# Moving the residual's scale and shift of two layer norms from VectorE to GpSimd

### What is the reference?

```python
def layer_norm(x, g, b):
    mu, var = mean(x), mean((x - mu) ** 2)
    return (x - mu) * rsqrt(var + LN_EPS) * g + b

def second_block(x, ...):
    h = layer_norm(x, ln_in_g, ln_in_b)
    for l in range(2):
        mix = token_mix(h, ...[l])          # pooling, a 31-tap conv, sparse attention with top-64
        h = layer_norm(ALPHA * h + mix, ln1_g[l], ln1_b[l])
        ffn = conv_ffn(h, ...[l])
        h = layer_norm(ALPHA * h + ffn, ln2_g[l], ln2_b[l])
    return h
```

### What was edited?

GpSimd makes the scale and shift of the residual for the norm ahead of each mix as well. It issues them at the place of the norm, as soon as the last transpose of x is done, ahead of its work in the mix; VectorE's two operations are gone. The order of the gains' landing is waited for as before, and ScalarE's wait for the residual in the mix stays.

```diff
@@ -1434,16 +1434,22 @@
                         step(j, bass.ds(i * (3 * T) + j * T, T), j, i)
                 step(0, slice(21 * T, 22 * T), 21)
 
-            def residual(l):
-
-                pool.wait_ge(pe_done, items["ln1_g_2", "ln1_b_2", KT * l][3].done)
-                pool.wait_ge(gains_landed["Z"], 32 * (l + 1))
-                g, b = (gains["Z"][:, z, :].unsqueeze(1).to_broadcast([P, NT, D]) for z in range(2))
+            n_residual = [0]
+
+            def residual(tag, where, landed_now):
+
+                x = items[tag][3]
+                pool.wait_ge(pe_done, x.done)
+                pool.wait_ge(gains_landed[where], landed_now)
+                g, b = (gains[where][:, z, :].unsqueeze(1).to_broadcast([P, NT, D]) for z in range(2))
                 gp.tensor_tensor(x_t[:], x_t[:], g, ALU.mult).then_inc(residual_scaled, 1)
-                pool.wait_ge(residual_scaled, l + 1)
+                n_residual[0] += 1
+                pool.wait_ge(residual_scaled, n_residual[0])
                 gp.tensor_tensor(x_t[:], x_t[:], b, ALU.add).then_inc(residual_ready, 1)
 
             for kind, arg in phases():
+                if kind == "ln" and arg[0] != "ln1_g_2":
+                    residual(arg, "sq", 48 if arg[0] == "ln_in_g_2" else 48 + 32 * (arg[2] // KT + 1))
                 if kind == "B":
                     seen_b += 1
                     pool.wait_ge(kr_ready, seen_b)
@@ -1465,12 +1471,10 @@
                     split_hidden()
                     tiles_before += FT
                     if kind == "ffn2":
-                        residual(arg)
+                        residual(("ln1_g_2", "ln1_b_2", KT * arg), "Z", 32 * (arg + 1))
                 if kind == "mix":
 
                     l = arg
-                    if l:
-                        pool.wait_ge(residual_ready, 2 * l)
                     gp.memset(conv_h[:, :, 0:PADW], 0.0)
                     x = items["m", l]["conv_g"]
                     pool.wait_ge(bank_free[x.bank], x.free)
@@ -2677,13 +2681,7 @@
                     link(v_.tensor_tensor(mixed[64:128, 1, :], pool_w4[64:128, 1, PADW:], inv_cnt[64:128, 1, :], ALU.mult))
                     v_.tensor_tensor(mixed[:], mixed[:], pool_u[:, :, PADW:], ALU.subtract).then_inc(mixed_ready, 1)
 
-                for u in us[0:2]:
-                    refill(u)
-                dve.wait_ge(gains_landed["sq"], 48 + 32 * l)
-                g, b = (gains["sq"][:, z, :].unsqueeze(1).to_broadcast([P, NT, D]) for z in range(2))
-                link(v_.tensor_tensor(x_t[:], x_t[:], g, ALU.mult))
-                v_.tensor_tensor(x_t[:], x_t[:], b, ALU.add).then_inc(residual_ready, 1)
-                for u in us[2:4]:
+                for u in us[0:4]:
                     refill(u)
                 dsts = (kidT.unsqueeze(1), qiT[:, 0:2, :], qiT[:, 2:4, :], kdT, qD[:, 0:2, :], qD[:, 2:4, :])
                 for n, (x, r, dst) in enumerate(zip(it["qk"], it["rot"], dsts)):
```

### What did one profiled run look like?

The page is one execution under the profiler, slowest core; times in us unless marked ns, Lnnn a source line. Parts: engine busy times, 40 slices in busy tenths (PEclk is TensorE's granted clock), DMA queues, the critical chain, the costliest instruction groups (busy, mean ns, idle before and its releaser), DMA issues.

```text
span 2364.8 us, 43372 instructions
## 1 busy us (share of the span) xinstructions
PE 2242.5 (95%) x17246; PEld 2125.4 (90%) x17246; DVE 1566.6 (66%) x2065; ACT 1123.3 (48%) x1447; POOL 373.8 (16%) x452
## 2 busy tenths in 40 slices
PE   8999998999999999999999999978999999888998
PEld 7899998799999999999989997978789888867996
DVE  6865547655467766654686554868677768767775
ACT  5653345544355554443555334535355453344553
POOL 0012100022000000120300210660011219200221
PEclk9999998999999999999999999988999999989999
DMA  6356642366544444565534665524357554425663
GB/s 206 122 150 187 195 144 89 100 166 188 186 153 146 148 156 147 157 192 181 172 126 121 187 217 169 153 89 160 98 161 196 203 148 132 148 72 159 181 211 107
DMA packets 432650, 367.81 MB, mean 156 GB/s; under 512 B 20732, under 2 KB 404352, under 8 KB 432520
## 3 DMA queue, kind: packets, MB, share of 16 engines
q1 hardware_dynamic: 430744, 364.56, 50.6%
q0 software_dynamic: 1264, 0.71, 0.1%
q10 hardware_dynamic: 512, 0.72, 0.1%
HBM read 364.89 MB, written 1.05 MB: 155 GB/s over the span
## 4 chain that ended last, share of the span: by engine, by line
PE 79%; DVE 9%; POOL 7%; ACT 3%; issue 2%; DMA 0%; SPq 0%; ACTq 0%; DVEq 0%; POOLq 0%
PE bank L512 70%; POOL hT L1487 3%; POOL Z L1489 3%; DVE weights_lo L2065 3%; PE bank L543 1%; PE bank L908 1%; ACT weights_hi L1525 1%; PE bank L1103 1%; PE bank L1135 1%; PE bank L821 1%; PE bank L922 1%; PE bank L1116 1%; POOL Z L1485 1%; PE bank L845 1%; PE bank L799 0%
## 5 line engine op out<-in xcount | busy, mean ns | idle before, releaser
L2065 DVE TENSOR_TENSOR weights_lo<-weights,weights_hi 128x2048 fp32r<-128x2048 f32 x343 | 802.8, 2342 | 440.1 <-ACT weights_hi L1525 437.5
L512 PE MATMUL bank<-h_hi,weights_hi 128*128 128x256 f32 x3520 | 1005.4, 286 | 28.5 <-DVE weights_lo L2065 17.7
L512 PE MATMUL bank<-h_lo,weights_hi 128*128 128x256 f32 x3520 | 993.8, 282 | 0.0
L512 PE MATMUL bank<-h_hi,weights_lo 128*128 128x256 f32 x3520 | 993.0, 282 | 0.0
L1525 ACT CAST weights_hi<-weights 128x2048 fp32r<-128x2048 f32 x343 | 654.4, 1908 | 527.1 <-PE bank L512 518.7
L512 PEld LDWEIGHTS bank<-h_hi,weights_hi 128*128 128x128 f32 x3520 | 673.8, 191 | 39.4 <-issue 32.5
L512 PEld LDWEIGHTS bank<-h_lo,weights_hi 128*128 128x128 f32 x3520 | 673.9, 191 | 1.5 <-issue 1.4
L512 PEld LDWEIGHTS bank<-h_hi,weights_lo 128*128 128x128 f32 x3520 | 673.3, 191 | 0.0
L1425 POOL CAST hid_hi<-hT 128x256 f32 (+1 forms) x132 | 52.4, 397 | 1517.4 <-DVE hT L2568 1098.9
L512 PE MATMUL bank<-hid_hi,weights_hi 128*128 (+1 forms) x528 | 147.4, 279 | 0.0
L512 PE MATMUL bank<-hid_lo,weights_hi 128*128 (+1 forms) x528 | 147.4, 279 | 0.0
(11 more groups left out here) (368 smaller groups left out, 3126.6 us busy)
## 6 DMA issues: line engine op xcount, KB each, us to landing
weights<-in_f_w_gu SPq DMA_DIRECT2D x176, 512.0 KB, 5.0
weights<-in_f_w_out SPq DMA_DIRECT2D x88, 512.0 KB, 4.3
weights<-in_w_up SPq DMA_DIRECT2D x88, 512.0 KB, 4.8
weights<-in_w_in SPq DMA_DIRECT2D x82, 512.0 KB, 4.5
weights<-in_c_w_qkv SPq DMA_DIRECT2D x72, 512.0 KB, 4.5
weights<-in_a_w_qkv SPq DMA_DIRECT2D x48, 512.0 KB, 4.6
weights<-in_w_down SPq DMA_DIRECT2D x44, 512.0 KB, 4.4
weights<-in_a_w_o SPq DMA_DIRECT2D x16, 512.0 KB, 4.2
```

The costliest lines, as they stand in the source:

```text
L512: mm = nc.tensor.matmul(out, x, y, start=(first and n == 0), stop=(last and n == 2), skip_group_check=True)
L2065: v_.tensor_tensor(w_lo[slot][:], raw[slot][:], w_hi[slot][:].bitcast(F32), ALU.subtract).then_inc(lo_ready, 1)
```

### How fast was the old version?

| what | value |
|---|---|
| time, median of 3 runs | 2364.77 us (2364.4 to 2366.6) |
| profiled execution: its time, its span | 2366.6 us, 2364.8 us |
| busy share of the span: PE, DVE, ACT, POOL | 95%, 66%, 48%, 16% |
| POOL's conv taps L1487, L1489 and L1485 in the chain that ended last | 3%, 3%, 1% of the span |
| one low part of a unit, DVE L2065 | 2342 ns mean, 343 times |

### What was predicted before the run?

The prediction took each mix to be bound by the chain from the norm's first h_lo through 144 matmuls to GpSimd's taps; 2 x (8.9 - 2.3) = 13.2 us slower gives 2378 us, 8 in 10 between 2370 and 2385.

### Faster or slower?

New time over old: 1.0059, so slower.

The changed kernel takes 2378.35 us, the median of 4 runs (2375.1 to 2380.83), against 2365.16 us before (4 runs, 2364.4 to 2366.6). The ratio is 1.0059, with a 95% interval of 1.0045 to 1.0074: 14 us slower, at least 10.6 us and at most 17.5 us. The profiled executions have spans of 2375.4 us and 2364.8 us.

The account below looks back on a forecast made before the run.

Parts of the forecast that it names:

- the two engines exclude each other for whole instructions: GpSimd's 128x2048 operations and VectorE's SBUF-to-SBUF tensor_tensor exclude each other; before, three low parts took 14.81 us together beside them.
- The sizes of the waits: At each mix's start, GpSimd's multiply holds up one h_lo about 4.4 us, its add the next about 4 us.
- What reaches TensorE, and the lower clock: TensorE's first tiles wait the full 8.4 us per mix; matmuls at the lower clock after idling add about 0.5 us.
- What is given back: GpSimd's first convolution tap, 6.71 us, is no longer held up by VectorE's residual add: 2.3 us off each mix.
- VectorE's own time there is slack: In each mix TensorE's start and the length of GpSimd's taps count; VectorE's own time is not on the path.
- nothing is made up later: TensorE has weights at hand, so no part of the delay in the mixes is recovered afterwards.
- The prediction's strongest other way: h_lo slips past GpSimd unhindered, only the shorter taps remain: 2360 us; chance of faster by over 0.2% was 0.06.

### Why was the prediction right, and where its sizes were off?

The prediction was 2378 us; the kernel took 2378.35 us, 14.0 us more than before (10.6 to 17.5 us), where 13.2 us had been forecast.

**Main cause.** GpSimd's multiply and add of 128x2048, moved to where the transposes end, each ran for 4.5 us with one of VectorE's h_lo waiting for its end (an h_lo is the subtraction that gives the low part of one 128x256 tile of the normed h), just where TensorE needs h_lo to start the mix. An h_lo takes 0.41 us; two in the first mix took 4.43 and 4.29 us, two in the second 4.13 and 4.28 us. Three runs isolate this. With both GpSimd operations kept but started only behind the eight h_lo, the kernel took 2364.65 us, a ratio of 0.9988 to the kernel before against 1.0059 for the change; with only the add put back behind them, 2369.51 us (1.0018); with both left in place but cut into sixteen operations of 128x256, 2363.24 us (0.9989). So neither GpSimd's doing the work nor its doing it at that moment costs the time, but long instructions at that moment, two in each mix. Between the change and the run with both behind the h_lo lie 0.71% of 2365 us, 16.8 us, over four held-up h_lo about 4.2 us each.

**That the two engines exclude each other for whole instructions: right.** The prediction read it from the end of the stage ahead of the second mix in the trace before, where three low parts of weight units beside GpSimd's multiply and add took 14.81 us in place of about 6.9 us. The new traces show the same from both sides: the h_lo ended 0.28 us behind GpSimd's instruction, and with only the add put back, where the first h_lo got through in 0.41 us, it was GpSimd's multiply that took 4.83 us instead of 4.50 us. The Trainium skill, "SBUF — State Buffer", section "Who interferes with whom", says that a VectorE instruction with two SBUF inputs contends with a GpSimd instruction that reads SBUF, and that the later of the two waits until the other is done. The traces agree: h_lo, with both inputs in SBUF, waited up to 4.0 us, while the gain and bias that reads PSUM kept its 0.53 us with GpSimd's add running.

**The sizes of the waits: right, a little high.** The prediction took 4.4 us for one h_lo and 4 us for the next, 8.4 us per mix. The records show 4.0 and 3.9 us more than a free h_lo in the first mix, 3.7 and 3.9 us in the second.

**What reaches TensorE, and the lower clock: near on average, wrong for each mix.** The prediction let the whole 8.4 us reach TensorE and added 0.5 us for matmuls at the lower clock, 8.9 us in each mix. The convolution, which waits for those matmuls, started 7.2 us late in the first mix and 8.8 us late in the second, counted from the norm ahead of it. In the first mix TensorE's first tiles already ran at a granted clock of 0.50, which is 1.2 GHz, before the change, so the clock cost nothing more. There the six matmuls of a tile take 1.3 us (0.21 us from one start to the next) while VectorE hands over a tile every 0.8 us, so part of the second hold-up was covered: TensorE began its second tile 7.3 us late although the two h_lo had lost 7.9 us. In the second mix TensorE's first tiles ran at 1.00, 2.4 GHz, before. After the change the granted clock fell to 0.50 while TensorE stood idle for 5.0 us ahead of the first h_lo, and it came back to 1.00 only at about 1939 us. The second tile began 7.5 us late, and the 1.3 us more until the convolution are the lower clock's. Windows of before, then of after (us, busy time of the engines, clock):
```profile
1479.00:1484.00 5.00, 4.81 (x22) 4.84 (x23) 4.66 (x13) 3.08 (x7) 0.00 (x0) 0.50 0.00 0
...
1922.00:1927.00 5.00, 4.49 (x35) 4.45 (x36) 4.97 (x14) 3.05 (x8) 0.00 (x0) 1.00 0.01 3
```
```profile
1483.00:1488.00 5.00, 1.88 (x7) 1.62 (x8) 5.00 (x4) 0.41 (x1) 4.48 (x2) 0.50 0.00 0
1488.00:1493.00 5.00, 5.00 (x31) 5.00 (x32) 3.73 (x11) 3.43 (x5) 0.00 (x0) 0.66 0.00 0
...
1927.00:1928.00 1.00, 0.00 (x0) 0.00 (x0) 1.00 (x1) 0.00 (x0) 1.00 (x1) 1.00 0.00 0
1929.00:1930.00 1.00, 0.00 (x0) 0.00 (x0) 1.00 (x1) 0.00 (x0) 0.96 (x1) 0.50 0.00 0
1930.00:1935.00 5.00, 1.67 (x7) 1.40 (x7) 5.00 (x4) 0.41 (x1) 4.67 (x2) 0.50 0.00 0
1935.00:1940.00 5.00, 5.00 (x29) 5.00 (x30) 3.72 (x11) 3.43 (x5) 0.00 (x0) 0.65 0.01 3
```

**What is given back: right in kind, slightly high.** The prediction took 2.3 us off each mix, as GpSimd's convolution no longer waits for VectorE's add. In the traces the convolution is 2.0 us shorter in each (79.7 to 77.7 us). With the scale and shift left out on both engines the kernel took 2362.92 us, 2.6 us less than before (0.2 to 5.0 us), against 4.6 us forecast and 4.0 us in the traces, both inside the interval. That VectorE's own time there is slack was right: it gave up 5.5 us per mix, and 11 us in all lie far outside that interval.

**What the sum leaves open.** The two mixes' traces give 7.2 + 8.8 - 4.0 = 12.0 us (12.1 us from the norm to the mask of the scores), where 13.2 us were forecast. The spans differ by 10.6 us and the medians of the runs by 13.2 us (the ratio makes it 14.0 us). The prediction held that nothing is made up later; in the traces about 1.4 us are. Behind the first mix's mask the kernel after was 5.2 us late, at the second mix's norm 4.2 us; at the second mask 11.0 us, at the end 10.6 us. Most visible is the first mix's attention, which made up 2.1 us, with a granted clock of 0.72 from 1639 to 1676 us against 0.69 from 1634 to 1673 us before, part of which was lost again behind it; no experiment here took this apart. That the medians agree with the forecast to 0.35 us is partly luck: seven executions of the changed kernel took between 2375.1 and 2383.7 us.

**The rival that fell.** The prediction's strongest other way was an h_lo that, short and alternating with operations that read PSUM, slips past GpSimd unhindered; that would have given 2360 us. It happened only where the h_lo began together with GpSimd's multiply (0.41 us), and nearly so with the work cut into sixteen short instructions (0.50 us).

### What carries over to other kernels?

Work moved to an idle engine is judged by the instructions it will run beside, not by that engine's idle time: GpSimd had 20 us free at this place in each mix, and 9 us of work put there, twice, cost 14 us in all. Give GpSimd long SBUF operations only where VectorE's two-input SBUF operations have slack, or cut them short: here one wait turned a ratio of 1.0059 into 0.9988 (0.9973 to 1.0003), and pieces of 128x256 gave 0.9989 (0.9979 to 0.9999) without any wait. Freeing an engine that is off the path is worth only what it stops holding up, here 2 us of 5.5 us per mix.

### What did the runs show of the hardware that was not expected?

Short GpSimd instructions cost VectorE much less than their length. With GpSimd's work in pieces of 128x256, the shortest of 0.74 us, an h_lo took 0.50 us instead of 0.41 us wherever an operation that reads PSUM lay ahead of it, and three in a row took 2.26 us instead of 1.09 us. GpSimd bore most of it: its single pieces took between 0.74 and 2.88 us:
```profile
L1448 POOL TENSOR_TENSOR xT<-xT,sq x16: 735/910/2876, 1478.1 to 1494.3; 128x256 f32<-128x256 f32 x16
```
The first tap of the convolution also showed how little the name of a slow instruction says: it fell from 6.71 to 0.55 us, and the whole convolution by only 2.0 us.
